# Eight-core hybrid attention and linear-attention block: both high halves of each pair of natural tiles rounded on ScalarE, ahead of the log gates

**Trace summary.** The page is one execution under the profiler, slowest core; times in us unless marked ns, Lnnn a source line. Parts: engine busy times, 40 slices in busy tenths (PEclk is TensorE's granted clock), DMA queues, the critical chain, the costliest instruction groups (busy, mean ns, idle before and its releaser), DMA issues.

```text
span 234.0 us, 4919 instructions; the slowest of 8 cores (230.5 to 234.0 us)
## 1 busy us (share of the span) xinstructions
PE 212.2 (91%) x1452; PEld 192.4 (82%) x1452; DVE 167.1 (71%) x307; ACT 146.5 (63%) x295; POOL 45.9 (20%) x87
## 2 busy tenths in 40 slices
PE   3698898888979989899899999999999999999990
PEld 3587897878979979798798989989986776888890
DVE  4663689769687797896978694469996949656532
ACT  2675886569475876845755274466749995964421
POOL 4003344231032220223000000400001135160110
PEclk9999999997999999999999999999999999999998
DMA  4999994672957632351040569425743411666022
GB/s 91 271 326 317 336 343 154 194 257 83 279 182 252 186 106 92 99 198 66 7 174 4 178 174 189 179 92 111 206 137 90 106 77 30 172 199 231 0 90 90
DMA packets 13160, 37.23 MB, mean 159 GB/s; under 512 B 1352, under 2 KB 4304, under 8 KB 13136
## 3 DMA queue, kind: packets, MB, share of 16 engines
q1 hardware_dynamic: 12992, 36.74, 51.3%
q10 hardware_dynamic: 144, 0.20, 0.2%
HBM read 35.87 MB, written 1.06 MB: 158 GB/s over the span
## 4 chain that ended last, share of the span: by engine, by line
PE 61%; ACT 8%; issue 8%; DVE 7%; DMA 7%; POOL 5%; SPq 1%; ACTq 1%; DVEq 0%; POOLq 0%
PE acc L1552 24%; PE m_bank L1530 9%; PE acc L1661 5%; PE acc L1481 5%; DMA xt_raw<-xt 3%; DMA x_raw<-w_kr 3%; ACT junk L700 3%; POOL rstd L575 2%; PE m_bank L1596 2%; DVE xt_s L1026 2%; PE m_bank L1481 2%; PE m_bank L1579 2%; PE m_bank L1678 2%; PE sfx L1697 2%; ACT l_abs L730 1%
## 5 line engine op out<-in xcount | busy, mean ns | idle before, releaser
L1552 PE MATMUL acc<-w_slot,xt_own 128*128 128x512 f32 x192 | 47.3, 396 | 0.0
L1530 PE MATMUL m_bank<-kw_s,x_s 128*128 128x256 f32 x336 | 43.6, 284 | 2.3 <-DVE kw_s L1122 2.3
L1530 PEld LDWEIGHTS m_bank<-kw_s,x_s 128*128 128x128 f32 x336 | 41.4, 191 | 3.0 <-issue 2.9
L1552 PEld LDWEIGHTS acc<-w_slot,xt_own 128*128 128x128 f32 x192 | 35.0, 188 | 7.7 <-issue 0.8
L1481 PE MATMUL acc<-wkr,xt_s 128*128 128x272 f32 x240 | 34.9, 300 | 5.6 <-DVE xt_s L1026 5.5
L431 DVE SCALAR_TENSOR_TENSOR w_slot<-w_raw,const,w_slot 128x512 fp32r<-128x512 f32 x48 | 34.7, 770 | 6.1 <-ACT w_slot L421 6.0
L1481 PEld LDWEIGHTS acc<-wkr,xt_s 128*128 128x128 f32 x240 | 32.3, 197 | 6.8 <-issue 6.8
L421 ACT ACTIVATE w_slot<-w_raw,const 128x512 fp32r<-128x512 f32 x46 | 30.3, 721 | 10.3 <-DMA w_raw<-w_groups 10.2
L572 POOL TENSOR_SCALAR ms<-ss 128x1 f32<-128x1 f32 x16 | 6.9, 431 | 76.0 <-ACT junk L700 76.0
L700 ACT ACTIVATE junk<-x_raw 128x1024 bf16<-128x1024 f32 x16 | 16.8, 1051 | 3.3 <-DMA x_raw<-x 3.3
L1026 DVE TENSOR_TENSOR xt_s<-xt_raw,xt_s 128x1024 fp32r<-128x1024 f32 x13 | 15.9, 1221 | 3.0 <-ACT xt_s L687 2.7
(11 more groups left out here) (194 smaller groups left out, 349.1 us busy)
## 6 DMA issues: line engine op xcount, KB each, us to landing
w_raw<-w_groups SPq DMA_DIRECT2D x28, 512.0 KB, 4.2
x_raw<-x SPq DMA_DIRECT2D x16, 512.0 KB, 4.5
xt_raw<-xt SPq DMA_DIRECT2D x14, 512.0 KB, 7.3
xt_raw<-xt_first SPq DMA_DIRECT2D x4, 256.0 KB, 6.4
bias<-bias_lines SPq DMA_DIRECT2D x1, 1024.0 KB, 11.0
y_flat<-x SPq DMA_DIRECT2D x1, 1024.0 KB, 9.1
out<-probs_t SPq DMA_DIRECT2D x2, 320.0 KB, 2.4
w_raw<-w_kr SPq DMA_DIRECT2D x2, 272.0 KB, 5.6
```

Source lines behind the costliest of these rows:

```text
L1530: last = nc.tensor.matmul(m_bank[kt // 2][:, kt % 2 * GKW:kt % 2 * GKW + GKW], x_s[:, s, a, kt * P:(kt + 1) * P], kw_s[:, w, s, :], start= ...
L1552: last = nc.tensor.matmul(acc[b][:, :], src, w_home(g)[:, w, kt, :], start=(kt == 0 and n == 0), stop=(kt == KT - 1 and n == 2))
```

**Timings so far.**

- time of the runs: 235.68 us median (234.91 lowest undisturbed)
- the profiled execution: its time, its span: 235.84 us, 234.0 us
- spans of the 8 cores: 230.5 to 234.0 us
- PE (TensorE) busy: 212.2 us, 91%
- DVE (VectorE) busy: 167.1 us, 71%
- ACT (ScalarE) busy: 146.5 us, 63%
- POOL (GpSimd) busy: 45.9 us, 20%
- the chain that ended last: PE 61%, ACT 8%, issue 8%, DVE 7%, DMA 7%, POOL 5%
- granted TensorE clock, mean of the slowest core: 0.988

**Computes.**

```python
def hybrid_layer(x, ...):
    h = rmsnorm(x, norm_gain)
    proj = h @ w_in
    q_a, k_a, v_a, z_a, q_g, k_g, v_g, z_g, r_g = split(proj)
    attn = sliding_window_attention(q_a, k_a, v_a, sinks, rel_bias) * silu(z_a)
    gk = log_sigmoid(r_g @ w_gate_up + b_gate) / 16
    o = gla_chunked(q_g, k_g, v_g, gk)      # state <- decay * state + sum k_to_end * v, in order of time
    gla = rmsnorm(o, gla_norm_gain) * silu(z_g)
    return x + concat([attn, gla]) @ w_out
# then a final rmsnorm; x is (1, 2048, 1024) float32
```

**Modification.**

`x_part_hi(2q)`, the rounding of the even natural tile of each pair to its high half, goes from VectorE's list to ScalarE's, for q = 1 to 7. The odd tile's was on ScalarE already. For q of 2 and more it stands on ScalarE just ahead of `log_gate(q)`; for q = 1 it stands behind `square_x(5)`. `x_part_lo` stays on VectorE and waits on the same semaphore.

```diff
@@ ScalarE, x_part_hi
-                    nc.scalar.activation(x_s[:, i % 2, 0, :], x_raw[:, i % 4, :], ACT.Copy).then_inc(x_hi[1], 1)
+                    nc.scalar.activation(x_s[:, i % 2, 0, :], x_raw[:, i % 4, :], ACT.Copy).then_inc(x_hi[i % 2], 1)
@@ ScalarE, loop over q
                         square_x(2 * q + 2)
                     elif q + 1 < PAIRS:
                         keys_out(2 * q + 2)
+                    if q >= 2:
+                        x_part_hi(2 * q)
                     log_gate(q)
                     if q == 0:
                         xt_part_hi(6)
...
                     if q + 1 < PAIRS:
                         square_x(2 * q + 3)
                     if q == 1:
+                        x_part_hi(2)
                         keys_out(4)
                         keys_out(5)
                         continue
@@ VectorE
-                def x_part_hi(i):
-
-                    dve.wait_ge(x_loaded[i % 4], 16 * (i // 4 + 1))
-                    if i >= 4:
-                        dve.wait_ge(m_filled, i - 3)
-                    nc.vector.tensor_copy(x_s[:, i % 2, 0, :], x_raw[:, i % 4, :]).then_inc(x_hi[0], 1)
-
@@ VectorE, loop over q
                     if q >= 2 and 2 * q + 4 < STEPS:
                         xt_part_lo(2 * q + 4)
-                    x_part_hi(2 * q)
                     if q == 2:
                         r_out(6)
                     if q >= 2:
```

**Estimate beforehand.** The prediction took a closed loop of waits through ScalarE, not TensorE alone, as the limit where the change acts. 3.15 us for pairs 3 to 5 plus 1.05 us for pair 6 took 235.7 to 239.9 us, range 237.3 to 241.4 us.

**After the run.** Change in run time: +3.3%.

The changed kernel took 243.15 us (median) against 235.3 us for the kernel before: 1.0328 times as long, with a 95% interval of 1.0296 to 1.0359, or 7.7 us more by that ratio. The forecast was 239.9 us, with a range that ended at 241.4 us.

What follows compares the result with a forecast made beforehand.

Steps and rivals of the forecast that it cites:

- The loop of waits: Pairs 3 to 5: the rounding ahead of Abs delays everything behind it by its full length, 3 x 1.05 = 3.15 us.
- The rival named first: GpSimd waits are really on VectorE's scan, pulled earlier, hiding ScalarE's microsecond: about 235.3 us; no chance of its own given.
- The sum of the loop: Pairs 3 to 6: four delays of 1.05 us add 4.2 us to 235.7 us, giving 239.9 us, slower by 1.8%.
- pair 6: No further keys, but the square of tile 15 leads through gate ranks to the weighted keys: another 1.05 us.
- VectorE's 0.69 us in each pair: The saving on VectorE lies beside the loop; TensorE does not wait for the low half it speeds: worth nothing.
- Pair 1 as nothing: Pair 1: the added rounding costs nothing, as ScalarE waits there for gate ranks anyway.
- the scan's effect on GpSimd: Scan now falling on GpSimd's small operations adds some tenths in each pair, to 241 us; no chance of its own given.
- Pair 2 and pair 7 as nil: Pair 2: 0.82 us of ScalarE idle time takes up nearly all the delay; pair 7: TensorE has projections meanwhile; nil.

Runs made afterwards that it cites:

- the kernel with the low halves made later: Changed kernel with pairs 2 to 6's roundings behind the square of tile 2q+3, pair 7's behind the log gates, VectorE's low halves later: 1.0339 of before.

**Why the prediction was wrong.**

The prediction gave 239.9 us, slower by 4.2 us; the kernel took 243.15 us, slower by 7.7 us (3.3%, interval 3.0 to 3.6%). The direction, the place and, nearly, the length added to the loop were right. The main missing part is TensorE's clock, which had no term in the sum.

**The loop of waits: right.** The prediction said that from pair 3 to pair 6 ScalarE's log gates stand in a closed loop (gates on TensorE, Abs, Exp, Ln and the square on ScalarE, the norm on GpSimd, the gate ranks and a low half on VectorE, the next keys on TensorE), and that an instruction of 1.05 us ahead of Abs lengthens each turn by itself. On core 3 the turns of pairs 3 and 4 went from 14.07 and 13.99 us to 15.16 and 15.11 us. A copy of the same length put in the same place in the kernel before, with VectorE's rounding kept, made it 3.05% slower; the same copy where ScalarE stood idle gave 235.1 and 235.7 us, the time before. With the move undone in pairs 3 to 6 alone the kernel was 0.8% slower than before, in place of 3.3%.

That a turn grew by 1.1 us, so near the 1.05 us of the instruction, is in part chance. In pair 4 on core 2 Abs starts 0.95 us behind the start of the new rounding, as ScalarE's instructions overlap a little, and GpSimd's three small operations of the norm took 2.16 us in place of 1.99 us. The rival named first (that the waits on GpSimd are waits on VectorE's scan) was half true: before, GpSimd's power took 1.32 us beside the scan, where it takes 0.55 us alone. But the scan comes behind ScalarE's logarithm, and measured from Abs it came only 0.17 us earlier than before (3.16 us in place of 3.33 us). Nothing was hidden by it.

**The sum of the loop, 4 x 1.05 = 4.2 us: near, and a little small.** With short transposes put into TensorE's waits, so that its clock held, the changed kernel and the kernel before differed by 1.018, or 4.2 us, with about 1.1 us either way. That it is the forecast's figure to the tenth is luck. In the traces of these two kernels the turns of pairs 3 to 6 together took 59.97 us against 55.46 us on core 3, which is 4.5 us, and pair 1 adds 0.3 us. Single terms were off: pair 6 gave 1.27 us (13.36 to 14.63) rather than 1.05 us.

**VectorE's 0.69 us in each pair as worth nothing: right in the loop. Pair 1 as nothing: wrong.** The prediction let pair 1 cost nothing, as ScalarE waits there for gate ranks anyway. In the changed kernel pair 1 took 10.54 us on core 3, where it had taken 10.13 us. In pair 1 the missing rounding let VectorE's scan start earlier, across GpSimd's power for the norm of tile 5, which took 1.48 us where it had taken 0.55 us (core 2 of the changed kernel and of the kernel before):

```profile
36.84 1.48 POOL L575 TENSOR_TENSOR rstd<-ms,neg_half 128x1 f32<-128x1 f32 x1
```

```profile
35.97 0.55 POOL L575 TENSOR_TENSOR rstd<-ms,neg_half 128x1 f32<-128x1 f32 x1
```

The next gate ranks, and with them the weighted keys of the first state product, came 0.4 us later. In the kernel before with the copy of 1.05 us on ScalarE from pair 2 on, which keeps VectorE's rounding, pair 1 took 10.14 us. The longer wait had a second price: the first state product was slow on 4 of 8 cores, as told below. The prediction had named the scan's effect on GpSimd as some tenths in each pair, on the way to 241 us. In pair 4 the path from the square to the low half did grow, but by 0.2 us (78.20 to 81.85 us before, 81.87 to 85.68 us after).

**Pair 2 and pair 7 as nil: right.** ScalarE's idle time ahead of the keys of tile 6 took up the delay; pair 2's period on core 3 was 17.06 us before and 16.97 us after, and from the last gate ranks to the last decays it was 8.0 us in both.

**The step that failed: TensorE's work behind a longer wait was priced as before.** The forecast added waiting time and left the matmuls as they were, 3.24 us for the 24 of a tile's keys. Where TensorE waited longer, the granted clock often fell to the lower of its two levels (1.2 of 2.4 GHz) behind the wait, for most of the time that the matmuls there took, and the same 24 took 4.77 us, 1.5 us more: a slow group. The kernel before waited 0.97 to 1.21 us in pairs 3 to 5 and had none of this there; its single slow group, on one core, stood behind a wait of 1.69 us in pair 2, and the other seven cores waited 1.55 to 1.70 us there without one. The changed kernel waited in pairs 3 to 5 first 0.2 to 0.8 us for the scan and then 1.25 to 1.8 us for the keys' tile, and had 15 slow groups of keys among the 32 of its 8 cores in pairs 2 to 5 (14 of them among the 24 of pairs 3 to 5), and 4 slow first state products behind waits of 2.1 or 2.5 us, 19 groups in all, 1 to 3 on each core. Filling the waits with transposes removed every slow group and made the changed kernel 0.8% faster, although TensorE had more to do. This is the step that took the time out of the range: 7.7 us less the 4.2 us that stay where the clock holds is 3.5 us, and 19 groups over 8 cores at 1.5 us are 3.6 us for each core. The pages showed it as TensorE's busy time, 217.0 us on a core with three slow groups against 212.2 us on a core with one, for the same 1452 matmuls, and as the mean clock of the cores, 0.971 to 0.987 against 0.988 to 0.997.

The Trainium skill, in "TensorE: Matmul & The Clock Gate", section "A second HAM failure mode: psum-queue depth-cycling", tells of a kernel in which short and frequent idle times between groups of matmuls made the clock swing between its two levels. The traces here agree: waits of 1.25 to 1.8 us between groups, and 24 matmuls in 4.77 in place of 3.24 us.

**The main cause of the measured 7.7 us**: one instruction of 1.05 us stands ahead of the log gates, in a loop of waits that closes through it in pairs 3 to 6. That is 4.2 us by itself by the times (4.5 us by the turns of the loop). The longer waits that it makes for TensorE, and that the slower pair 1 makes for the first state product, let the clock fall behind them, which makes up the rest, some 3 to 3.5 us. Not settled is which of two equal waits is followed by a low clock: on core 2 a wait of 1.36 us was (4.78 us for 24 matmuls) and one of 1.70 us was not (3.24 us). The traces point to the idle time close by and not to one wait alone, but no run tests it: behind waits of 1.25 to 1.36 us with a wait of 0.7 or 0.8 us for the scan just ahead 5 groups of 8 were slow, and behind waits of 1.23 to 1.36 us without one, in the kernel with the low halves made later, none of 24.

**What to carry to other kernels.**

Follow the chain of waits around once; if it closes on itself, an instruction inside it costs its length at every turn, whatever the busy shares say, and the same instruction in the idle time of the same engine costs nothing (six copies of 1.05 us: 7 us ahead of the log gates, nothing measurable ahead of the wait for the gate ranks). When a change makes TensorE wait longer, add a term for the clock: look on all cores whether some matmuls behind the longest waits are already slow in the profile before, and take one slow group for each wait that grows to that length as the most that it can cost (1.5 us here, against 1.05 us for the delay itself). In pairs 3 to 5 here 14 of 24 such waits had one. Moving work off an engine that is not on the chain can cost too, when what remains on it starts earlier and stands in another engine's way.

**What the runs showed of the hardware.**

- Work added to TensorE's waits can make a kernel faster: 9 transposes, 1.14 us, in front of the keys left 0.37 us of the wait, and the next 24 matmuls took 3.23 us, where 24 behind the unfilled wait took 4.78 us. The changed kernel went from 1.0328 to 1.0251 of the time before; the kernel before, whose clock seldom fell, lost 0.7% by the same transposes.
- Waits of equal length are not followed by the same clock. In pair 2 of the kernel before all 8 cores waited 1.55 to 1.70 us for the keys' tile; on one of them the 24 matmuls behind took 4.78 us, on seven 3.24 us.
- GpSimd's small operations on one column stand still while VectorE's scan or subtraction reads two operands from SBUF. With one behind the other the mean square took 1.13 us and the power 1.39 us, where they take 0.19 and 0.55 us alone. The Trainium skill, in "SBUF — State Buffer", section "🔬 SBUF: two separate sides", says that VectorE and GpSimd share a pair of ports as a lock, and that a VectorE operation with two inputs in SBUF holds off a GpSimd operation that reads there; the rows agree.
